# Three small vector loads of the second layer, moved within the DMA queue at the seam between two layers

## The edit

The call of `load_vectors` for the second layer moves up in SyncE's list: from between the two `qk` loads to the place directly behind the expert loop, ahead of `ada` 0 to 2. Its three transfers, their sizes and their targets stay as they are, and so does its wait for `set_up`, a semaphore that is raised once at the start of the program. No other engine's list changes. SyncE's list passes the three vectors over the three `ada` loads, the waits for `y_lat` and `y_ctx`, the six reads of the sums, `ada` 3 and `qk` 0.

```
@@ -2406,6 +2406,7 @@
                 for s in range(6):
                     last[s] = ("unit_done", l * PER["unit_done"] + 6 * NE - 5 + s)
                 if l + 1 < DEPTH:
+                    load_vectors(l + 1)
                     for j in range(3):
                         load((l + 1, "ada", l + 1, j))
                 if l == 0:
@@ -2416,7 +2417,6 @@
                 if l + 1 < DEPTH:
                     load((l + 1, "ada", l + 1, 3))
                     load((l + 1, "qk", 0))
-                    load_vectors(l + 1)
                     load((l + 1, "qk", 1))
                     for t in range(LT):
                         sp.wait_ge(sem("x_tile"), l * PER["x_tile"] + t + 1)
```

## What the kernel has to compute

```
def reference(x, c, ctx, c_ctx, norm_gain, ada_w, ada_b, w_in, mlstm_gate_bias, ..., router_w, w_gate, w_up, w_down):
    for l in range(DEPTH):
        need_ctx = l < DEPTH - 1
        g = norm_gain[l]
        mod_l = jnp.split((jax.nn.silu(c) @ ada_w[l] + ada_b[l])[:, None, :], N_MOD, axis=-1)
        h_l = modulate(rmsnorm(x, g[0]), mod_l[0], mod_l[1])
        y_l, y_c = mixer(h_l, h_c, w_in[l], mlstm_gate_bias[l], ...)
        x = x + mod_l[2] * rmsnorm(y_l, g[1])
        h2 = modulate(rmsnorm(x, g[2]), mod_l[3], mod_l[4])
        x = x + mod_l[5] * rmsnorm(ec_moe(h2, router_w[l], w_gate[l], w_up[l], w_down[l]), g[3])
    return x
```

## The kernel as it stood

| what | value |
|---|---|
| median of three timed runs | 2513.94 us (2513.86 to 2515.93) |
| the profiled execution | 2518.66 us |
| its span, first to last instruction | 2516.9 us |
| mean granted TensorE clock | 0.975 |
| TensorE busy | 2372.9 us (94%) |
| VectorE, ScalarE, GpSimd busy | 671.0, 635.9, 556.6 us |
| moved by DMA | 595.71 MB, mean 237 GB/s |
| packets under 512 bytes | 16136 of 161745 |

### Profiler output for the unedited kernel

The page is one execution under the profiler, slowest core; times in us unless marked ns, Lnnn a source line. Parts: engine busy times, 40 slices in busy tenths (PEclk is TensorE's granted clock), DMA queues, the critical chain, the costliest instruction groups (busy, mean ns, idle before and its releaser), DMA issues.

```text
span 2516.9 us, 36593 instructions
## 1 busy us (share of the span) xinstructions
PE 2372.9 (94%) x15108; PEld 1516.1 (60%) x15108; DVE 671.0 (27%) x1395; ACT 635.9 (25%) x1151; POOL 556.6 (22%) x311
## 2 busy tenths in 40 slices
PE   6989999999999799999999699999999989999998
PEld 3758878888888344444444476877788743333332
DVE  2271064201023310111111425046110442222223
ACT  4353253312234111111011535344322410000001
POOL 2143231325420011111101314432466010000000
PEclk9999999999999799999999899999999989999999
DMA  6271440221332799999999637332324499999996
GB/s 249 97 277 63 129 115 21 76 76 51 109 134 76 264 389 388 389 387 392 392 389 394 240 107 279 92 101 69 94 93 143 172 366 427 429 428 429 429 429 286
DMA packets 161745, 595.71 MB, mean 237 GB/s; under 512 B 16136, under 2 KB 57488, under 8 KB 142608
## 3 DMA queue, kind: packets, MB, share of 16 engines
q1 hardware_dynamic: 147936, 562.49, 58.4%
q0 software_dynamic: 10224, 25.73, 3.7%
q10 hardware_dynamic: 3488, 6.11, 0.7%
HBM read 576.37 MB, written 21.07 MB: 237 GB/s over the span
## 4 chain that ended last, share of the span: by engine, by line
PE 86%; DMA 6%; DVE 3%; ACT 2%; issue 1%; POOL 1%; DVEq 0%; SPq 0%; ACTq 0%; POOLq 0%
PE ps L1041 21%; PE ps L483 20%; PE ps L1051 10%; PE ps L477 10%; PE ps L911 6%; PE ps L920 4%; PE ps L1060 2%; DMA zone<-in_w_up 2%; PE ps L805 1%; PE ps L822 1%; DMA ring_lo<-in_w_gate 1%; DMA zone<-u_dram 1%; PE ps L493 1%; PE ps L1102 1%; PE ps L791 1%
## 5 line engine op out<-in xcount | busy, mean ns | idle before, releaser
L483 PE MATMUL ps<-hi_r,ring_r 128*128 128x512 f32 (+1 forms) x1792 | 475.6, 354 | 3.4 <-POOL ring_r L2130 3.4
L1041 PE MATMUL ps<-ring_lo,zone 128*32 128x256 f32 (+1 forms) x3072 | 430.8, 488 | 2.0 <-DMA ring_lo<-in_w_gate 1.2
L483 PEld LDWEIGHTS ps<-hi_r,ring_r 128*128 128x128 f32 x1792 | 317.1, 190 | 51.1 <-POOL ring_r L2130 3.8
L2130 POOL TENSOR_TENSOR ring_r<-ring_lo,ring_r 128x2048 fp32r<-128x2048 f32 (+1 forms) x58 | 240.2, 4146 | 371.0 <-ACT ring_r L1157 337.4
L1041 PEld LDWEIGHTS ps<-ring_lo,zone 128*32 128x32 f32 (+1 forms) x3072 | 159.3, 123 | 266.8 <-issue 239.3
L483 PE MATMUL ps<-lo_r,ring_r 128*128 128x512 f32 (+1 forms) x896 | 315.7, 352 | 0.0
L1051 PE MATMUL ps<-zone 128*64 128x512 f32 (+1 forms) x2048 | 292.7, 497 | 18.7 <-ACT zone L1523 16.3
L477 PE MATMUL ps<-ring_r,hi_r 128*128 128x512 f32 (+1 forms) x736 | 229.6, 394 | 0.3 <-POOL ring_r L2130 0.3
L1051 PEld LDWEIGHTS ps<-zone 128*64 128x64 f32 (+1 forms) x2048 | 118.5, 125 | 178.0 <-issue 158.8
L483 PEld LDWEIGHTS ps<-lo_r,ring_r 128*128 128x128 f32 x896 | 169.9, 190 | 23.1
L477 PEld LDWEIGHTS ps<-ring_r,hi_r 128*128 128x128 f32 x736 | 135.2, 190 | 28.7 <-issue 1.5
(11 more groups left out here) (345 smaller groups left out, 2742.1 us busy)
## 6 DMA issues: line engine op xcount, KB each, us to landing
zone<-in_w_down SPq DMA_DIRECT2D x64, 2048.0 KB, 17.5
ring_lo<-in_w_gate SPq DMA_DIRECT2D x62, 2048.0 KB, 16.3
zone<-in_w_up SPq DMA_DIRECT2D x32, 2048.0 KB
ring_lo<-in_w_up SPq DMA_DIRECT2D x30, 2048.0 KB, 17.5
ring_lo<-in_w_in SPq DMA_DIRECT2D x52, 1024.0 KB, 5.3
ring_lo<-in_ada_w SPq DMA_DIRECT2D x22, 2048.0 KB, 9.9
ring_lo<-in_w_branch SPq DMA_DIRECT2D x24, 512.0 KB, 6.3
zone<-v_dram SPq DMA_DIRECT2D x128, 64.0 KB, 1.9
```

The costliest lines, as they stand in the source:

```text
L483: i = mm(dst[:, t0:t0 + tw], b[:, kk, f * P:(f + 1) * P], a[:, k, t0:t0 + tw], start=start and n == 0, stop=stop and n == 2)
L1041: i = mm(bank(((2, 4), (3, 5))[s // 2][gi])[j * M:(j + 1) * M, 0:W], xeT[:, k, c0:c0 + M], w[:, k % 4, j * W:(j + 1) * W], start=(k == 0), ...
L2130: i = G.tensor_tensor(unit_lo(slot, ring_r)[:, x * w:x * w + w], unit_lo(slot)[:, x * w:x * w + w], unit_hi(slot, ring_r)[:, x * w:x * w + ...
```

## A guess before measuring

The prediction took a chain of transfers, then single steps, in the seam between layers as the bound. +1.1 us ahead of ada 0 to 2 and 0 at the old place, added to 2513.94, gave 2515.0 us, range 2510.4 to 2518.7.

## On the chip

The edit hardly moved the run time (+0.15%).

Over twenty runs of each kernel, the changed one takes 2517.38 us in the median (2513.10 to 2521.87), the kernel before 2514.17 (2511.50 to 2521.68). The ratio is 1.0015, with a 95% interval of 1.0009 to 1.0021: slower by 2.3 to 5.3 us. The forecast was 2515.0, or +1.1 us, in a range of 2510.4 to 2518.7. The time is in the range and the sign of the shift is right, but its size is about three times the forecast and lies outside the 0 to +1.7 us that the prediction gave for the shift itself.

The account below looks back on a forecast made before the run.

Parts of the forecast that it names:

- rival 3: TensorE's clock comes up 2 us later against the seam's first products, which lose about 1 us: +2.1 us; chance 0.04.
- The bound: At the seam between layers, a chain of transfers, then single steps, bounds; the vectors are 28 us early for TensorE.
- Part 2, nothing to gain: Old place behind the first qk weights: VectorE's 3.2 us wait for x stores vanishes, gaining 0, bounds -0.3 and 0.
- No hole opens: SyncE's queue stays busy though the vectors hold SyncE 13.8 us; ada 0 is issued 8 us before its turn.
- One of the signs that I had named as fatal: The prediction is wrong if a hole opens in the DMA rows between 1375 and 1395.
- What the vectors cost the queue: The vectors take 2.2 us of SyncE's queue, bounds 0.3 and 4.0; ada 0 to 2 land 2.2 us later.
- The scatter: GpSimd's last scatter, now beside weights throughout, takes 8.0 us like the other fifteen instead of 6.86: 1.1 us later.
- The sum: Ahead of ada 0 to 2 +1.1 us, at the old place 0: +1.1 us, added to the 2513.94 median.
- the two arms: Reads of the sums start at the later of 1397.0 + V (queue) and 1399.3 + 1.1 (scatter).
- Rival 1: The 2.3 us hole before the sums' reads takes the vectors, scatter not slowed: 2512.4 to 2513.9; chance 0.18.
- Rival 2: Vectors stop the queue ahead of the sums' reads as long as SyncE: +3.7 at 6 us, +11.5 at 13.8; chance 0.06.
- V: The vectors' cost in SyncE's queue ahead of the sums' reads, taken as 2.2 us, bounds 0.3 and 4.0.

Follow-up runs that it names:

- e_early: The kernel before, with the vectors loaded ahead of the first layer's expert loop; ratio to the kernel before 1.0017, in its repeat 1.0002.
- e_last: The kernel before, with the vectors moved behind the stores of x; ratio to the kernel before 0.9998, in its repeat 0.9998.
- e_gw: The changed kernel, with only the gate weights moved, router weights and biases back between the qk loads; ratio to the kernel before 1.0005.
- e_late: The kernel before, vectors in their old place, SyncE also waiting for VectorE's last scaled expert input before the modulation blocks; ratio to it 1.0018.

## Review

### Why the prediction was right or wrong

**The time and the shift.** That the time lies in the range is in part luck: the range had the runs' spread of 2.07 us and rival 3's 1.0 us added to it. The shift, 2.3 to 5.3 us, is above the +1.7 that the working allowed, because of the three steps called wrong or too small below.

**The bound.** Right. In all thirteen traces of the table the seam ends about as long after the first sum, and the vectors had 28 us to spare where they were.

**Part 2, nothing to gain.** Right, to what traces can tell: VectorE's wait for the stores of x vanished, and e_early and e_last have it gone too, with seams of 51.2 and 50.6 us against 51.1. In e_last the first product is released by GpSimd's split, as I had said.

**No hole opens.** Wrong. The step took the issue time of 13.8 us over from a place where the queue had room at first. Behind the last refill the queue is full, so the first vector alone takes 6.47 us, SyncE is free after 19.7 us, and of the 8 us of cover ahead of ada 0 some 2.4 are left, by the prediction's own reckoning, while the rows show the full rate only 2.6 us after its issue. One of the signs that I had named as fatal, a hole in the DMA rows between 1375 and 1395, is there: 1372 to 1374 in the changed kernel's trace is 1379 to 1381 in the time of the one before. By that sign the working was wrong. TensorE's wait ahead of ada 2 did not grow to 5.5 us either: it was 2.81, since ada 1 was late as well, by 4.38 us of waiting.

**What the vectors cost the queue.** Too small: 2.2 us, bounds 0.3 and 4.0, where ada 2 came 5.3 us late. One vector costs 1.7 us by e_gw. The 5.3 hold the hole too, so the packets' own part is only estimated above, at 3.3 us for two. My sum took the other bytes out at the rate of a full queue, as if they lost nothing beside the packets; no run tests that step by itself.

**The scatter.** The step that missed most. The mechanism is right, as e_late shows: with the blocks late, the last scatter runs beside weights all through. The size is not: I took the fifteen others for a measure (8.0 us), but those ran beside packets of 4.0 KB, and this one runs beside 7.8 KB. It takes 10.0 us, so the term is +3.1 and not +1.1. Nor was 6.86 us the scatter's own time: in the kernel before, e_early, e_last and their repeats, where ada 2 starts 18.0 to 19.0 us into the seam, the scatter lands 0.9 to 1.0 us after that start, so there its end follows the end of the blocks.

**The sum.** Its form held. With the measured terms the reads start at the later of 1397.0 + 5.3 = 1402.3 and 1399.3 + 3.1 = 1402.4 in the time of before, which is 3.1 us late; the first sum came 25.78 - 22.64 = 3.1 us late, the seam 3.8, and the total 2.3 to 5.3. That the two arms are late by the same amount was foreseen by nothing in the prediction; each hides the other.

**The rivals.** Rival 1 fell: the scatter was slowed. Rival 2 was nearer in its direction than the 0.06 that I gave it. It put V at 6 us with +3.7; V was 5.3. I had set aside the Trainium skill's fixed cost for each small transfer ("DMA: Bandwidth & Descriptors", section "Anatomy of one DMA — SWDGE (gpsimd) path"), about 6 us for three, as not borne out. The delay of 5.3 us is near that size, but it holds a hole, and it does not come in three equal parts: 1.7 us for one vector, 4.4 for two, 5.3 for three; so no run here shows that the fixed cost is what was paid. Rival 3 is not seen: the split ended at 54.8 us of the seam and the first product began at 54.9, and in the two microseconds from the first product on the granted clock is 1.00 in both kernels, as the windows of the kernel before and the changed one show:

```profile
1429.57:1431.57 2.00, 2.00 (x11) 1.69 (x12) 2.00 (x4) 1.68 (x3) 1.92 (x2) 1.00 0.13 50
```

```profile
1426.23:1428.23 2.00, 2.00 (x14) 1.69 (x13) 1.41 (x2) 1.56 (x2) 1.92 (x2) 1.00 0.00 0
```

### What to carry to other kernels

A transfer that nobody waits for is not free where it stands: look at what is queued behind it, and at when the queue's issuer comes free again, with the queue as full as it is at the new place. Before two transfers are said to share the engines at a known price, compare the length of their packets, not only how busy the queue is. Where two things are late by the same amount, mending one shows nothing.

### What the runs showed of the hardware

Two vectors of 64 KB and one of 8 KB, 0.14 MB in all, in rows of 64 bytes, held SyncE for 19.7 us behind a full queue, and the transfers behind them came 5.3 us late, a hole in the queue included. An accumulating scatter on GpSimd's queue took 7.5, 8.0 and 10.0 us beside packets of 1.9, 4.0 and 7.8 KB on SyncE's, which moved 2.02, 2.16 and 2.42 MB in six microseconds; while both queues moved, they moved nearly equal numbers of packets. I had taken a full queue as the only thing that counts.
